# A decode step on one core: scores of the next sequence ahead of turn, a fifth expert slot, results stored through row indices

**Profiler page.** One profiled execution on the slowest core, in us unless ns is written; L12 is line 12 of the kernel. 1 busy time (PEld: TensorE's weight loads), 2 busy tenths in 40 slices (PEclk: granted clock), 3 DMA queues, 4 the chain that ended last, 5 costly groups with the idle time before them and its releaser, 6 DMA issues.

```text
span 801.0 us, 11372 instructions
## 1 busy us (share of the span) xinstructions
PE 640.7 (80%) x4340; PEld 380.3 (47%) x4340; DVE 298.8 (37%) x764; ACT 181.2 (23%) x473; POOL 112.9 (14%) x147
## 2 busy tenths in 40 slices
PE   4799999997698888889768988687777878787720
PEld 2356556643475555555335774444343434343400
DVE  2503110225844454553324247252424242423217
ACT  2211000004742333333040134211111111111113
POOL 3021200111023323332000003010000000000020
PEclk9989999999999999999988976799999899999975
DMA  9997787956059999999534073469999999999843
GB/s 318 408 372 257 247 296 274 389 210 256 21 210 329 353 367 360 369 374 368 214 139 177 0 316 126 163 258 419 422 417 421 418 422 418 420 419 420 337 124 102
DMA packets 51148, 238.94 MB, mean 298 GB/s; under 512 B 5555, under 2 KB 5740, under 8 KB 34597
## 3 DMA queue, kind: packets, MB, share of 16 engines
q1 hardware_dynamic: 30226, 145.80, 45.3%
q0 software_dynamic: 12784, 77.33, 25.8%
q10 hardware_dynamic: 8098, 15.28, 5.4%
HBM read 220.51 MB, written 17.87 MB: 298 GB/s over the span
## 4 chain that ended last, share of the span: by engine, by line
PE 49%; DMA 27%; DVE 15%; ACT 3%; issue 2%; SPq 1%; POOL 1%; ACTq 1%; POOLq 0%; DVEq 0%
DMA ring<-w 19%; PE ps L1484 9%; PE ps L1758 8%; PE ps L1488 5%; PE ps L1671 5%; PE ps L1629 4%; DVE work L1098 4%; DMA ring<-w_in 4%; PE ps L1607 3%; PE ps L1767 2%; PE ps L1383 2%; PE ps L1599 2%; PE ps L1590 1%; DVE p_half L1111 1%; DMA ring<-cache_moba_k,v_row 1%
## 5 line engine op out<-in xcount | busy, mean ns | idle before, releaser
L1758 PE MATMUL ps<-ring,work 128*64 128x256 f32 x1024 | 134.2, 422 | 28.3 <-DMA ring<-w 24.5
L1758 PEld LDWEIGHTS ps<-ring,work 128*64 128x64 f32 x1024 | 81.8, 151 | 72.0 <-issue 45.9
L1484 PE MATMUL ps<-xh,ring 128*128 128x320 f32 x256 | 73.4, 446 | 6.9 <-DMA ring<-w_in 6.9
L1283 DVE TENSOR_SCALAR work<-work 128x128 f32<-128x128 f32 x32 | 15.7, 489 | 159.7 <-ACT work L785 159.7
L1590 PE MATMUL ps<-cst,ring 128*128 128x128 f32 x512 | 63.7, 281 | 3.2 <-DVE work L1098 2.5
L1484 PEld LDWEIGHTS ps<-xh,ring 128*128 128x128 f32 x256 | 49.6, 197 | 29.0 <-DMA ring<-w_in 7.1
L1590 PEld LDWEIGHTS ps<-cst,ring 128*128 128x128 f32 x512 | 57.3, 143 | 9.3 <-DVE work L1098 7.5
L1767 PE MATMUL ps<-ring,work 128*64 128x512 f32 x256 | 60.6, 593 | 0.7 <-ACT work L789 0.4
L547 POOL COPY work<-work 128x512 f32 x32 | 19.6, 614 | 228.0 <-PE ps L1758 211.0
L702 ACT COPY work<-ps 128x512 f32<-128x512 f32 x64 | 32.5, 622 | 79.5 <-PE ps L1590 79.5
L785 ACT ACTIVATE work<-ps 128x128 f32<-128x128 f32 x32 | 8.9, 277 | 153.6 <-PE ps L1758 153.6
(11 more groups left out here) (330 smaller groups left out, 787.9 us busy)
## 6 DMA issues: line engine op xcount, KB each, us to landing
ring<-w SPq DMA_DIRECT2D x96, 1024.0 KB, 13.8
ring<-w_ada SPq DMA_DIRECT2D x4, 4096.0 KB, 13.4
ring<-w_ada SPq DMA_DIRECT2D x4, 2048.0 KB, 13.6
ring<-w_in SPq DMA_DIRECT2D x2, 4096.0 KB, 34.4
scr_y<-work ACTq DMA_DIRECT2D x64, 128.0 KB, 6.1
ring<-w_in SPq DMA_DIRECT2D x2, 2048.0 KB, 28.4
ring<-w_out SPq DMA_DIRECT2D x1, 4096.0 KB, 13.7
scr_y<-work POOLq DMA_DIRECT2D x1, 2304.0 KB, 15.2
```

Of the source, the lines that this page charges most:

```text
L1283: steps = [lambda: ts(s, s, 1.0, None, ALU.add), lambda: nc.vector.reciprocal(s, s), lambda: tt(s, s, a, ALU.mult), lambda: tt(hid[:, par, ...
L1484: last = mm(ps[r % 4][:, 0:NT], wv[:, k, col:col + P], hT[:, k, :], start=(k == 0), stop=(k == KC - 1))
L1758: last = mm(o, h_cur[:, par, c, :], w[:, c, f], start=(c == 0), stop=(c == KC - 1))
```

**Starting point.**

| | us |
|---|---|
| median of three runs | 802.9 (801.97 to 806.49) |
| profiled execution, its own time | 803.05 |
| its span, first to last instruction | 801.0 |

**Reference program.**

```
past_k = cache_k[page_table].reshape(DB, -1, H, Dh)          # fox and moba: keys and values by page
s = einsum('bqhd,bthd->bhqt', q, k) * HEAD_DIM ** -0.5 + bias
o = einsum('bhqt,bthd->bqhd', softmax(s), v)
x = x + gate1 * (concat(rmsnorm(o_fox), rmsnorm(o_moba)) @ w_out)
expert_id, weight = top 2 of the best group, per token       # 640 (token, expert) rows
y = (silu(x_e @ w1[e]) * (x_e @ w3[e])) @ w2[e]              # per expert e, on its rows
out = rmsnorm(x + gate2 * sum over the token's two rows of weight * y)
```

**Change tried.**

*Sequence attention.* TensorE's order becomes `turn_keys(p+1)`, `turn_output(p-1)`, `pair_scores(p+1)`, `turn_pair(p)`, `pair_values(p)`, with `pair_scores(0)` ahead of the loop. The 16 key groups go in turn to ACT (even) and DVE (odd), semaphores `kt_a` and `kt_v`. `pair_scores(p)` now also waits for the exponentials of p-1. The transposed own keys go to bank 4 in place of bank 2.

*Experts.* A fifth slot takes expert 4 alone, once: w1 and w3 in `work` where `h_rows` was, w2 in `xh` where `hT` was. SP issues w2 behind the loads of `h_rows`, w1 and w3 when the sorting transposes have ended. Expert e above 4 uses slot (e-5) mod 4. `scr_y` is now packed: 640 rows and the overflow area. DVE makes `y_row`, a row index per partition and expert, with indices past the end for partitions beyond the expert's rows; POOL stores `y_st` by one indirect transfer per expert, three experts behind its block copies, and transfers past the bound are left out. ACT no longer issues stores. POOL's loop is written out; the other engines' loops run 6 turns of 4 with the ends written out.

```diff
-        scr_y = nc.dram_tensor("scr_y", ((NE + MAXOV) * BLK, D), F32).ap()
+    scr_y = nc.dram_tensor("scr_y", (ASSIGN + MAXOV * BLK, D), F32).ap()
+    y_halves = scr_y[0:ASSIGN, :].rearrange("r (h n) -> (r h) n", h=2)
...
+        w13_at = [s[:, 0:2 * KC * DE] for s in eslot] + [work[:, 5632:5632 + 2 * KC * DE]]
+        w2_at = [s[:, 2 * KC * DE:] for s in eslot] + [xh[:, 3 * D:3 * D + FC * D]]
...
+        TURNS = (NE - ES - 1) // ES
+        FIRST = ES + 2
+        LAST = FIRST + TURNS * ES
+        def place(e):
+            return (e, 1) if e <= ES else ((e - ES - 1) % ES, (e - ES - 1) // ES + 2)
...
+        def key_evac(p, j):
+            g, c, q = j // 8, j % 8 // 2, j % 2
+            return (kt[g][:, c, 512 * q:512 * q + 512].rearrange("p (a t x) -> p t a x", a=2, t=4),
+                    ps[4 + j % 4][:, :].rearrange("p (t a x) -> p t a x", a=2, t=4))
...
             sp.dma_start(h_rows[:, 2:], hv[:, 2:]).then_inc(S["h_in1"], 16)
+            sp.wait_ge(S["htok_tp"], 12)
+            sp.dma_start(w2_of[ES], w2[0, ES].rearrange("(k p) n -> p k n", p=P)).then_inc(exp_in[ES], 16)
+            sp.wait_ge(S["sort_tp"], 2 * (ASSIGN // P))
+            sp.dma_start(w1_of[ES], w1[0, ES].rearrange("(p k) n -> p k n", p=P)).then_inc(exp_in[ES], 16)
+            sp.dma_start(w3_of[ES], w3[0, ES].rearrange("(p k) n -> p k n", p=P)).then_inc(exp_in[ES], 16)
...
-                    load_expert_dyn(turn * ES + ES + k, k, exp_in[k])
+                    load_expert_dyn(turn * ES + ES + 1 + k, k, exp_in[k])
...
+            def store_block(e):
+                pool.wait_ge(S["y_ev_a"], e + 1)
+                pool.wait_ge(S["y_ev_v"], e + 1)
+                pool.indirect_dma_start(y_halves, bass.IndirectOffsetOnAxis(y_row[:, e:e + 1], 0), y_st[:, e % 2, :],
+                                        None, bounds_check=2 * ASSIGN - 1, oob_is_err=False
+                                        ).then_inc(S[f"y_dma{e % 2}"], 16)
-            for e in range(4):
+            for e in range(NE):
                 block_columns(e, e % 2, e < 2)
+                if e >= 3:
+                    store_block(e - 3)
+            for e in range(NE - 3, NE):
+                store_block(e)
...
             pick(0)
-            fox_keys(0)
+            turned_keys(0, 0, 16)
+            pick(1)
+            turned_keys(1, 0, 8)
+            pair_exp(0)
+            turned_keys(1, 8, 16)
             for p in range(NB):
-                if p + 1 < NB:
-                    pick(p + 1)
-                    fox_keys(p + 1)
-                pair_exp(p)
+                if 0 < p < NB - 1:
+                    turned_keys(p + 1, 0, 16)
                 pair_turned(p)
+                if p + 2 < NB:
+                    pick(p + 2)
+                if p + 1 < NB:
+                    pair_exp(p + 1)
...
-            moba_keys(0)
+            turned_keys(0)
+            pair_bias(0)
             for p in range(NB):
-                pair_bias(p)
+                if p + 1 < NB:
+                    turned_keys(p + 1)
+                pair_sums(p)
                 if p:
                     pair_output(p - 1)
                 if p + 1 < NB:
-                    moba_keys(p + 1)
-                pair_sums(p)
+                    pair_bias(p + 1)
                 pair_scaled(p)
...
+            link(ts(rowf, cnt, const("row_no"), float(2 * ASSIGN), ALU.is_le, ALU.mult))
+            link(stt(rowf, start, 2.0, rowf, ALU.mult, ALU.add))
+            link(ts(rowf, rowf, const("row_half"), None, ALU.add))
+            link(nc.vector.tensor_copy(y_row[:], rowf))
...
+                        j = 8 * g + k
+                        if j >= 4:
+                            pe.wait_ge(S["kt_v" if j % 2 else "kt_a"], 8 * p + (j - 4) // 2 + 1)
...
             def pair_scores(p):
                 pe.wait_ge(S["pick_set"], p + 1)
+                if p:
+                    pe.wait_ge(S["p_exp"], p)
...
+            pair_scores(0)
             for p in range(NB):
-                pair_scores(p)
+                if p + 1 < NB:
+                    turn_keys(p + 1)
                 if p:
                     turn_output(p - 1)
                 if p + 1 < NB:
-                    turn_keys(p + 1)
+                    pair_scores(p + 1)
                 turn_pair(p)
                 pair_values(p)
...
```

More of the change, by code:

```diff
@@ L424, in load_expert_dyn @@
                 sp.dma_start(w2_of[k], expert_at(w2, e, "o (k p) n -> p (o k) n")).then_inc(inc, 16)
-            with sp.Fori(0, NE // ES - 1) as turn:
+            with sp.Fori(0, TURNS) as turn:
                 for k in range(ES):
                     sp.wait_ge(exp_free[k], turn + 1)
-                    load_expert_dyn(turn * ES + ES + k, k, exp_in[k])
+                    load_expert_dyn(turn * ES + ES + 1 + k, k, exp_in[k])
+            for e in range(TURNS * ES + ES + 1, NE):
+                k = e - (TURNS * ES + ES + 1)
+                sp.wait_ge(exp_free[k], TURNS + 1)
+                load_expert(e, k, exp_in[k])
             sp.wait_ge(S["tabs"], 1)
@@ L1244, in _ @@
             link(tt(place_m, tmp3, rank, ALU.add))
-            link(tt(place_m, place_m, base64.unsqueeze(1).broadcast_to([P, 3, NE]), ALU.add))
+            link(tt(place_m, place_m, start.unsqueeze(1).broadcast_to([P, 3, NE]), ALU.add))
             for a in range(2):
@@ L1249, in _ @@
             link(nc.vector.tensor_copy(posu[:].rearrange("p (a t) -> p a t", a=2), poss))
-            link(nc.vector.tensor_copy(start_i[:], start[0:1, :]))
             jb = const("iota_ov", 1).unsqueeze(2).broadcast_to([1, MAXOV, NE])
@@ L1769, in block_out, with step_hidden @@
                 last.then_inc(freed, 1)
-            def step_hidden(e, k, turn):
-                pe.wait_ge(exp_in[k], turn * 48 + 48)
+            def step_hidden(e, par, k, used):
+                pe.wait_ge(exp_in[k], used * 48)
                 pe.wait_ge(S["hx"], e + 1)
@@ L1788, in step_turn, with pe_step @@
                     pe.wait_ge(S["hid_t"], e)
[L1789 to L1793 removed]
+                block_turn(par)
+            def pe_step(e):
+                step_hidden(e, e % 2, *place(e))
                 if e == 1:
                     step_turn(0, 0)
[L1796 to L1804 removed]
+                step_out(e - 1, (e - 1) % 2, place(e - 1)[0])
+                step_turn(e, e % 2)
+            step_hidden(0, 0, *place(0))
+            for e in range(1, FIRST):
+                pe_step(e)
+            with pe.Fori(0, TURNS) as turn:
+                for k in range(ES):
+                    e = turn * ES + FIRST + k
+                    step_hidden(e, k % 2, *place_in_turn(turn, k))
+                    step_out(e - 1, (k - 1) % 2, k)
+                    step_turn(e, k % 2)
+            for e in range(LAST, NE):
+                pe_step(e)
+            step_out(NE - 1, 1, place(NE - 1)[0])
             pe.wait_ge(S["y_ev_a"], NE)
```

157 lines of the change are left out of this document (74 added, 83 removed).

**Estimate beforehand.** Page pairs bound closely by TensorE and DMA, experts by DMA alone: 803.05 us less 22 (sequences), less 16 (experts), plus 0.5 (last store) is 765.5, median 0.15 lower; forecast 765, range 752 to 783.

**Outcome.** Faster: a run takes 4.7% less time than it did.

| | us, median | range, runs | ratio to before, 95% interval |
|---|---|---|---|
| before, beside the changed kernel | 804.7 | 801.97 to 808.15, 4 | |
| changed kernel | 766.2 | 764.43 to 770.08, 4 | 0.9526 [0.9467, 0.9584] |
| changed kernel, once more (see the runs) | 766.1 | 762.2 to 770.07, 6 | 0.9539 [0.9500, 0.9579] |

A forecast was written before the change was run, and what follows sets the result against it.

The forecast's parts named there:

- Sequence stage: Eight page pairs: new order and alternating evacuations end the last values at 390 instead of 412.1 us, -22.
- two at TensorE's pace: Sequence stage after values 0: two periods still at TensorE's pace, 19.5 and 19.9 us, data being ahead.
- four at 21.2: Later pairs: four periods bound by page transfers at 21.2 us, between 20.1 and 22.4.
- Rivals 1 and 4: Sequence stage: gathers already at their limit (772), or requests not early enough (778); periods stay 22.9 us; together 0.17.
- the stops of 0.42 and 1.82: TensorE's waits per pair, in key turning and before weights' turning: alternating evacuations, 0.3 us per group against 0.45, remove them.
- 6.9 lost there: First pair: scores of pair 1 stand before values 0, which end at 258.5 against 251.6 us, costing 6.9.
- Expert stage: Expert weight streaming: fifth slot and fewer stored rows make 213 us of 229.1, -16, bounds -19 and -8.
- The period of 7.85: Expert loads: 7.85 us per expert instead of 8.18, near the 7.75 by bytes, for 27 loads.
- 7.87: Expert period by the skill's descriptor swizzle rule, partitions dealt in fours: stage 0.5 us longer than in the sum.
- Rival 2: Expert stage: the stores save nothing, 8 us less gain, 773; chance 0.13 alone, 0.07 with rival 1 (780).
- Rival 3: Expert stage: the stores' round trip decides, evacuations wait for landings, 805 us or more; chance 0.06.
- The final sum: End of kernel: the last store goes through GpSimd, 3.9 us in place of issue 0.5 plus 2.9, +0.5.

The follow-up runs named there:

- the halved values: Changed kernel without the second half of each pair's value rows (output wrong there), 6.29 MB per pair instead of 8.39: 755.0 us, 0.938.
- the order alone: Changed kernel with its new order but the old eviction share (ScalarE the first eight key groups, VectorE the last eight): 762.5 us, 0.9508 of the kernel before.
- The alternation by itself: Changed experts with the old sequence order, key evictions shared in turn by ScalarE and VectorE: 805.4 us, 1.0042 of the kernel before.
- the experts alone: Kernel before with only the expert part of the change (five slots, indexed stores): 788.6 us, 0.9826.
- no rows: Changed kernel with every row index past the end, no expert result stored, buffer zero-filled at the start: 771.8 us, 0.9588 of the kernel before.
- rows dealt out: Changed kernel with each block's 64 rows dealt out over the partitions by a strided GpSimd copy: 767.6 us, 0.9549 of the kernel before.
- the sequences alone: Kernel before with only the sequence part of the change (new order, evictions in turn): 783.2 us, 0.9803.
- the filling: Zero-filling of the result buffer at the start, in the changed kernel with no expert results stored: 771.8 us, 0.9588 of the kernel before.

**Why the prediction was right.**

**Sequence stage: -22 forecast, -21.1 and -21.8 measured.** Its pieces came out too: values of pair 0 end 39.1 us after the first key turning (forecast 37.7), six pairs later 124.2 after that (124.2), the last pair takes 6.9 (7.3). That the six pairs agree to the tenth is luck: the forecast had two at TensorE's pace (39.4) and four at 21.2 (84.8); only the first ran at TensorE's pace (19.3), and five took 104.9. The period of the later pairs is (386.2 - 281.3)/5 = 21.0 against 21.2, and it is the transfers', as the halved values show. TensorE's own is 19.2 (19.5). Rivals 1 and 4 (22.9 a pair) fall: gathers move 406 GB/s when they have no gaps.

One reason in it was wrong. "The evacuations alternate [...] so the stops of 0.42 and 1.82 go": the order alone removes the 1.82 and leaves 0.28 of the 0.42, since the statistics then stand behind VectorE's groups and not ahead of them. The alternation by itself makes a stop of 3.48, and beside the new order it costs the stop of 2.82 in the first pair, which the forecast saw as part of the bargain (6.9 lost there).

And one gain was not named. Of the eight value blocks of before, five ran partly at the lower clock, as these two of its timeline; the one in the earlier trace rows took 3.66 (granted clock 0.73 from 362 to 367 us, 1.00 from 339.6 to 343.3):

```profile
362.07 4.95 PE L1629 MATMUL ps<-ring,work 128*32 128x256 f32 x64
...
385.72 5.07 PE L1629 MATMUL ps<-ring,work 128*32 128x256 f32 x64
```

Together these five are 6.6 us over 3.66 each. Four of them, and not the transfers, make the six full periods of before 23.3 in the mean out of 22.36; the 22.9 of rivals 1 and 4 is that mean with the shorter last pair taken in. The sum holds this gain all the same, since it sets undisturbed pairs (4.16 for the values) against the measured end of 412.1. In the changed kernel all eight take 3.66. In the trace with the experts alone all eight take 4.9 to 5.4, hence its 195.6. In the two slower traces every block comes just after a stop of 1.82 (the last one of 6.45) ahead of the weights' turning; in the changed kernel only the last has a stop there, of 0.20. Since the stop comes ahead of blocks of both kinds, it is not all that decides; what else does stays open.

**Expert stage: -16 forecast, -11.9 and -14.2 measured.** Two terms were too small. The period of 7.85 became 7.94 to 8.03: the forecast kept little for valid rows that "may not spread evenly", and they make the tail. The Trainium skill, "DMA: Bandwidth & Descriptors", section "The descriptor swizzle", deals partitions out to the engines in fours; by it 7.87 had been estimated. The runs agree in kind (no rows, no tail; rows dealt out, half the tail), but the last engine was later than the rule makes it: two stored pairs per store in place of the 1.25 of an average engine, 0.159 us each, are an estimated 3 us in 27 experts, and the tail was 6.6 and 6.3. What else that engine carried is open. Besides, the first slot came free 11.6 us after the first hidden block and not 9.9, because the first two hidden blocks ran partly at the lower clock (8.81 and not 7.13 together; granted clock 0.59 from 495.8 to 498 us and 0.73 from 498 to 501, where it was 1.00 throughout before), as they did in most runs with the new sequence stage. TensorE's timeline, changed and before:

```profile
495.81 8.81 PE L1821 MATMUL ps<-ring,work 128*64 128x256 f32 x64 [2.54 <-POOL work L581]
```

```profile
516.65 7.13 PE L1758 MATMUL ps<-ring,work 128*64 128x256 f32 x64 [2.52 <-POOL work L547]
```

The run with the sequences alone has the 8.81 too, and an expert stage of 252.9; against that the changed kernel's two are 13.9 and 16.2 shorter, so slot and stores gave nearly what was forecast, and part of the difference is this lower clock behind the new sequence stage, which the sum does not have. What brings it there stays open. By medians the experts gave 17 on top of the sequences (783.2 to 766.1) and 13.6 alone. Rival 2 falls: with plain stores in their place the time is 775.9, and a left-out pair of rows takes 0.009 us in the packet records. Rival 3 falls: stores land in 6.6 us at the median, and no evacuation waited for one.

**The rest.** The final sum, with the last store ahead of it, took 33.5 and 33.1 us against 33.4 (+0.5 forecast). The middle stages were 1.9 and 1.5 shorter and the start 2.2 and 1.5 longer, neither of them in the sum; they nearly cancel. The longer start is not shown to be the change's: over the traces (the one with the filling apart) it lies between 220.1 and 224.3, and at 220.1 to 220.9 in three with the new order. In all, the two traces are 32.7 and 36.3 us shorter than that of before, and the medians 38.5 and 37.5, where 37.5 was forecast; that 765 and 766.2 lie so close is in part luck.

**What to carry to other kernels.**

When a profile shows an engine waiting for a copy, look first at what stands ahead of that copy in its engine's list: moving the whole next step ahead removed the stops here, and sharing the copies between engines without it made them longer. A gain that ends in a transfer limit can be priced from bytes and the busy share of the gappy windows before. And an operation off the path still counts where it holds up another engine's operation that is on it.

**What the runs showed of the hardware.**

- A row left out of an indirect store by its bound is not free of packets: each of the 32 stores has 80 (64 pairs of rows and one completion per engine), and in the packet records a stored pair takes 0.159 us (4096 bytes), a left-out pair 0.009 us (8 bytes).
- VectorE's tensor-scalar operation of the experts took 0.23 us alone, 0.51 beside GpSimd's copy of 0.61, 1.04 beside one of 1.15. The Trainium skill, "SBUF — State Buffer", section "Who interferes with whom", says that GpSimd and VectorE's two-port modes, which a tensor-scalar operation can enter, use one shared pair of ports, held for a whole instruction by whichever issues first, while the other waits; the trace agrees, since the operation ends 0.1 us behind the copy both times.
- The clock held 1.00 from 270 to 364 us in both traces of the changed kernel, where TensorE's longest stops were 1.29 and 1.56 us; with stops of 1.82, before and with the experts alone, it was 0.95 and 0.93 there.
- Indexed stores from GpSimd cost it 0.98 us each in issue, the gathers 0.94.
